# Order of the products and weight refills inside one expert step of a two-layer-plus-one transformer kernel on one core

## The chip, the cores and the metric

The kernel runs on one core of one Trainium2 chip. The metric is the device time of that core in microseconds (us), the median over runs.

## What is computed

Three transformer layers over 256 tokens of width 1024, in fp32: two layers of a first block and one of a second. Each layer has a mixer (attention and linear-recurrence variants) and a hierarchical mixture of experts (MoE): a group is picked for each token, two experts in it, and every expert is a gated feed-forward. The change stands in the MoE part alone, whose rule in the reference is

```python
for e in range(N_EXPERTS):                       # 32 experts
    hid = jax.nn.silu(t @ w_gate[e]) * (t @ w_up[e])      # w1, w3: 1024 x 512
    out = out + combine[:, e:e + 1] * (hid @ w_down[e])   # w2: 512 x 1024
```

`combine` is zero for an expert that a token did not pick. Each of the matrices w1 (gate), w3 (up) and w2 (down) of one expert is 2 MB of fp32, and a layer has 32 x 3 of them, 192 MB.

## The kernel before

`expert_stage` (L151) builds one MoE stage, and the program has three of them, l0_moe, l1_moe and s_moe, each behind a mixer stage. Tokens are sorted by expert, and every expert computes on a window of 64 seats (32 of each of two tile halves). One "round" of the loop does all 32 experts; here one round is enough.

**TensorE (PE).** The function `tensor` issues for each expert e, in program order: `up_first` (L343/L348, product with w1), `turn` (L371, two transposes of the hidden values of expert e-1), `up_second` (L348, product with w3), `scatter` (L406, adds the output of expert e-2 into the accumulators), on odd e `turn_sel` (L395, transposes of the selection weights), and `down` (L385, product of expert e-1 with w2). This order is written by hand in `step` (L428 to L444). The steps 1 to 5 are written out; from expert 6 on they stand in a hardware loop (`Fori(1, E // 6)`), six experts to a turn, and the last two experts are written out after it.

**Other engines.** For expert e, ScalarE (ACT) waits for the w3 product and applies Silu (L573), VectorE (DVE) multiplies (L834) and copies the transposed result from PSUM (L836), the selection transposes (L839) and the output of `down` (L482; in the third stage half of it is copied by ACT and half by DVE, L479). ACT also copies the input window of expert e+2 into `xw` (L564), in its program order behind Silu.

**Weights.** w1, w3 and w2 each have three buffers ("slots"), 9 x 2 MB. Before a stage starts, the weights of experts 0 to 2 are fetched; w1 of expert 3 goes in two halves of 1 MB into the activations' tiles x and h (`load_spare`, L110), which are free then. SyncE (SP) issues every weight transfer on one queue. `sync` (L214) does it in a fixed order, and each issue is preceded by a wait for the product that read the slot's old content: `refill_w1` (L113, waits for w1_used), `refill_w3` (L116, waits for up_done), `refill_down` (L129, waits for down_done). A wait that isn't met holds everything behind it on SP. In `refill(k, off)` (L248) the order is written by hand; k is the turn of the loop, off the expert in it, and k = 0 is the piece written out ahead of the loop, which refills for experts 3 to 5:

```python
experts 3..5 (k = 0):  w1(4) w3(3) | w1(5) w3(4) w2(3) | w1(6) w3(5) w2(4)
from 6 on (k >= 1):    w3(6) w2(5) w1(7) | w3(7) w2(6) w1(8) | ...
```

w3(4) there waits until the w3 product of expert 1 is done, w2(3) for the w2 product of expert 0, w3(5) and w2(4) for those of experts 2 and 1, w3(6) and w2(5) for those of experts 3 and 2. The refills of the last experts (L263 to L272) are written out after the loop.

Of the kernel before, what the change touches and what calls it, by code (L numbers as in the profile page):

```python
# [150 lines left out]
def expert_stage(nc, stage, experts, x, h, hT, gate1, scale2, shift2, gate2, norm_w, consts, mem, ps, x_banks, turn_banks, following=None, store=None,  # L151
# [58 lines left out]
    def steps(eng):  # L210

        return eng.value_load(nsteps[0:1, 0:1], min_val=1, max_val=ROUNDS)
# [5 lines left out]
    def sync(sp, loads=None):  # L218

        sp.wait_ge(out_made, 4)  # L220
        experts.load_up(sp, 2, 0, 1)
        sp.wait_ge(x_kept, 4)
        experts.load_down(sp, 2, 0, 1)
        sp.wait_ge(rows_ready, TILES)
        sp.wait_ge(placed, 1)
        experts.load_spare(sp, 0, x)
        sp.wait_ge(steps_ready, 1)
        sp.wait_ge(gathered, len(GATHERS))
        experts.load_spare(sp, 1, h)
        rounds = steps(sp)  # L230
        with sp.Fori(0, rounds) as r:
            def refill_w1(k, off):

                early = isinstance(k, int) and k == 0 and off <= experts.SPARE + 3
                sp.wait_ge(w1_used, r * E + k * 6 + (off - 3 if early else off - 2))
                experts.load_w1_of(sp, (off - 1) % 3, k * 6 + off)

            def refill_w3(k, off):

                sp.wait_ge(up_done, r * E + k * 6 + (off - 2))  # L240
                experts.load_w3_of(sp, off % 3, k * 6 + off)

            def refill_down(k, off):

                sp.wait_ge(down_done, r * E + k * 6 + (off - 2))
                experts.load_down_of(sp, off % 3, k * 6 + off)

            def refill(k, off):  # L248

                early = isinstance(k, int) and k == 0  # L250
                if early:
                    refill_w1(k, off + 1)
                refill_w3(k, off)
                if not early or off > 3:
                    refill_down(k, off - 1)
                if not early:
                    refill_w1(k, off + 1)

            for off in range(3, 6):
                refill(0, off)  # L260
            with sp.Fori(1, E // 6) as k:
                for off in range(6):
                    refill(k, off)  # L263
            last = E // 6
            refill_w3(last, 0)
            refill_down(last, -1)
            refill_down(last, 0)
            refill_w1(last, 1)
            sp.wait_ge(up_done, r * E + (E - 3))
            experts.load_last_w3(sp, 1)  # L270
            sp.wait_ge(down_done, r * E + (E - 3))
            experts.load_last_down(sp, 1)  # L272
            with sp.If(rounds > r + 1):

                sp.wait_ge(down_done, r * E + E)
                experts.load_spare(sp, 0, x)
                experts.load_spare(sp, 1, h)
                for slot, u, pair in ((0, 0, 0), (1, 1, 0), (2, 0, 1)):
                    experts.load_up(sp, slot, u, pair)
                    experts.load_down(sp, slot, u, pair)  # L280
        if following is not None:
            for n, freed in zip(range(following.AHEAD), (w1_used, up_done, down_done)):
                sp.wait_ge(freed, rounds * E)
                following.load(sp, n)
        if store is not None:
            sp.wait_ge(xw_ready, rounds * E + 1)
            loads(sp)
            for t in range(TILES):
                for c in range(2):
                    cols = slice(c * 512, (c + 1) * 512)  # L290
                    sp.wait_ge(end_ready, 2 * t + c + 1)
                    sp.dma_start(store[:, t, cols], h[:, t, cols]).then_inc(stored, 16)
            sp.wait_ge(stored, 16 * 2 * TILES)
# [10 lines left out]
    def tensor(pe):  # L304
# [48 lines left out]
        def up_first(e, u, place, fresh=False):  # L353

            slot, nth = place
            pe.wait_ge(xw_ready, e + 1)
            if not fresh:
                pe.wait_ge(hm_ready, e - 1)
            if slot is None:
                up(spare, H1[u], experts.spare_landed, w1_used, u, nth)  # L360
            else:
                up([experts.slots[slot][0][:, c] for c in range(DC)], H1[u], w1_landed[slot], w1_used, u, nth)

        def up_second(u, slot, nth, ahead=None):
            up([experts.slots[slot][1][:, c] for c in range(DC)], H3[u], w3_landed[slot], up_done, u, nth, ahead)
# [8 lines left out]
        def down(e, slot, nth, fresh=False, ahead=None):  # L374

            pe.wait_ge(hT_copied, e + 1)
            if not fresh:
                for c in y_copied:
                    pe.wait_ge(c, e)
            pe.wait_ge(w2_landed[slot] if ahead is None else experts.spare_landed, (nth if ahead is None else ahead) * 16)  # L380
            for k in range(4):
                if ahead is not None and k == 2:
                    pe.wait_ge(w2_landed[slot], nth * 16)
                for half in range(2):
                    m = nc.tensor.matmul(bank_Y[64 * half:64 * half + 64, :],  # L385
                                         hTs[:, k % 2, (k // 2) * 64:(k // 2) * 64 + 64],
                                         experts.slots[slot][2][:, k, half * 512:half * 512 + 512],
                                         start=(k == 0), stop=(k == 3), skip_group_check=True)
            m.then_inc(down_done, 1)
# [22 lines left out]
        with pe.Fori(0, rounds) as r:  # L412
            base = r * E

            def turn_of(k, off):

                return off % 3, r * experts.LOADS[off % 3] + k * 2 + (off // 3 + 1)

            def first_of(k, off):

                if isinstance(k, int) and k * 6 + off == experts.SPARE:
                    return None, r * 3 + 2
                slot = off if isinstance(k, int) and k * 6 + off < experts.SPARE else (off - 1) % 3
                nth = 1 if isinstance(k, int) and k * 6 + off < experts.SPARE else k * 2 + ((off + 2) // 3)
                return slot, r * experts.LOADS_W1[slot] + nth

            def step(k, off):

                e, first = base + (k * 6 + off), isinstance(k, int) and k == 0
                slot, nth = turn_of(k, off)  # L430
                before = turn_of(k, off - 1) if off else turn_of(k - 1, 5)
                u, second = off % 2, first and off == 1
                q = r * PAIRS + (k * 3 + off // 2)
                up_first(e, u, first_of(k, off), second)
                if u == 0:
                    pe.wait_ge(selT_copied, q)
                turn(e - 1)
                up_second(u, slot, nth)
                if not second:
                    scatter(e - 2, u, q - 1)  # L440
                if u == 1:
                    pe.wait_ge(hT_copied, e)
                    turn_sel(q)
                down(e - 1, *before, second)  # L444

            up_first(base, 0, first_of(0, 0), True)
            up_second(0, *turn_of(0, 0))
            for off in range(1, 6):
                step(0, off)
            with pe.Fori(1, E // 6) as k:  # L450
                for off in range(6):
                    step(k, off)
            last, q, end = E // 6, r * PAIRS + (PAIRS - 1), base + (E - 1)
            up_first(end - 1, 0, first_of(last, 0))
            pe.wait_ge(selT_copied, q)
            turn(end - 2)
            up_second(0, *turn_of(last, 0))
            down(end - 2, *turn_of(last - 1, 5))
            turn(end - 1)
            scatter(end - 3, 0, q - 1)  # L460
            scatter(end - 2, 1, q - 1)
            pe.wait_ge(hT_copied, end)
            turn_sel(q)
            down(end - 1, *turn_of(last, 0))
            up_first(end, 1, first_of(last, 1))
            up_second(1, *turn_of(last, 1), r + 5)
            scatter(end - 1, 0, q)
            turn(end)
            down(end, *turn_of(last, 1), False, r * 3 + 3)
            scatter(end, 1, q)  # L470
# [415 lines left out]
    def under_way(pool):  # L886
# [3 lines left out]
        for signal in (down_done, silu_done, hT_copied):  # L890
            pool.wait_ge(signal, 1)

    return sync, tensor, scalar, vector, out_made, under_way


# [3435 lines left out]
```

## Time and profile before

| what | value |
|---|---|
| median of 3 runs | 2014.53 us (2013.28 to 2018.7) |
| the profiled execution | 2012.33 us, span 2010.6 us |
| PE matmul busy | 1878.9 us (93% of the span) |
| PE weight loads busy | 938.8 us (47%) |
| DVE / ACT busy | 502.9 us (25%) / 361.8 us (18%) |
| moved by DMA | 727.07 MB, mean 362 GB/s |
| granted TensorE clock | 0.993 of full speed |

The profiled execution is one of the program's executions, 2.2 us shorter than the median. Its span is what the views are measured in; 1.7 us lie around it. Busy shares are averages over six stages with different limits; the rows for single stretches stand below. Times in rows are us from the start of the span; a matmul row's "x16" counts instructions, and what stands in square brackets is how long the engine was idle before the row and what released it. "PEld" is the weight load of TensorE, "SPq" the issue of a transfer by SP.

### The profile page before, as it was taken

How to read it: one execution, taken by the hardware profiler on the slowest of the kernel's cores; microseconds unless marked ns; L12 is line 12 of the kernel's file. 1: busy time of each engine (PE TensorE's matmuls, PEld its weight loads, DVE VectorE, ACT ScalarE, POOL GpSimd, SP SyncE). 2: the span in 40 equal slices, each digit the busy share in tenths (PEclk: the TensorE clock that was granted, in tenths of full speed). 3: DMA queues.
4: the chain of work that ended last, by engine and by line, in shares of the span. 5: the costliest groups of instructions: out<-in, count | busy, mean ns of one | idle time of the engine just before them, and what ended most of it. 6: DMA issues, size and time to landing. Idle time of an engine off the chain costs nothing. (4 is left out here: it accounts for less than half of the span.)

```text
span 2010.6 us, 29251 instructions
## 1 busy us (share of the span) xinstructions
PE 1878.9 (93%) x11670; PEld 938.8 (47%) x11670; DVE 502.9 (25%) x1201; ACT 361.8 (18%) x804; POOL 3.1 (0%) x7
## 2 busy tenths in 40 slices
PE   6999999998888999999998888999999999998887
PEld 3444544444444345544444444455545544444443
DVE  1345311111111333511111111324544211111112
ACT  2332200000000232310000000224322111111111
POOL 0000000000000000000000000000000000000000
PEclk9999999999999899999999999999999999999999
DMA  9979999999999885899999999842238999999997
GB/s 355 313 264 349 423 426 426 427 428 428 428 428 416 297 288 197 355 427 426 427 428 428 428 428 427 284 156 96 85 126 342 419 426 427 427 428 428 428 428 304
DMA packets 117842, 727.07 MB, mean 362 GB/s; under 512 B 19471, under 2 KB 25978, under 8 KB 79754
## 3 DMA queue, kind: packets, MB, share of 16 engines
q1 hardware_dynamic: 116472, 725.26, 88.9%
q10 hardware_dynamic: 1298, 0.78, 0.2%
q8 instruction: 54, 0.88, 0.2%
q14 instruction: 18, 0.15, 0.0%
HBM read 724.17 MB, written 1.84 MB: 361 GB/s over the span
## 5 line engine op out<-in xcount | busy, mean ns | idle before, releaser
L348 PE MATMUL psum<-arena,norm_w 128*64 128x256 f32 x6048 | 722.4, 390 | 73.8 <-DMA arena<-in_moe_w_dram 46.7
L348 PEld LDWEIGHTS psum<-arena,norm_w 128*64 128x64 f32 x6048 | 419.9, 134 | 374.5 <-DMA arena<-in_moe_w_dram 68.2
L385 PE MATMUL psum<-arena,hT 128*64 128x512 f32 x1536 | 350.8, 598 | 6.4 <-DMA arena<-in_moe_w_dram 2.4
L573 ACT ACTIVATE hT<-psum 128x256 f32<-128x256 f32 x96 | 36.9, 384 | 994.8 <-PE psum L348 994.8
L385 PEld LDWEIGHTS psum<-arena,hT 128*64 128x64 f32 x1536 | 105.4, 136 | 210.3 <-issue 205.5
L2462 PE MATMUL psum<-arena,hT 128*128 128x512 f32 (+1 forms) x352 | 152.5, 582 | 0.4 <-DVE hT L2822 0.4
L482 DVE TENSOR_TENSOR hT<-psum,arena 128x512 f32<-128x512 f32 x64 | 44.3, 692 | 332.5 <-PE psum L385 332.5
L836 DVE COPY hT<-psum 128x256 f32<-128x256 f32 x96 | 40.8, 425 | 327.4 <-PE psum L371 327.4
L406 PE MATMUL psum<-hT 32*128 32x512 f32 x768 | 108.6, 638 | 2.4 <-DVE hT L482 1.6
L2462 PEld LDWEIGHTS psum<-arena,hT 128*128 128x128 f32 x352 | 64.3, 190 | 67.0 <-issue 63.9
L564 ACT COPY norm_w<-arena 128x256 f32 x192 | 78.7, 410 | 69.7 <-issue 69.5
L3817 PE MATMUL psum<-arena,hT 128*128 128x512 f32 x192 | 86.5, 605 | 0.9 <-DVE hT L4141 0.9
L839 DVE COPY hT<-psum 128x256 f32<-128x256 f32 x48 | 20.4, 425 | 231.2 <-PE psum L395 231.2
L3219 PE MATMUL psum<-arena,hT 128*128 128x512 f32 (+1 forms) x160 | 66.1, 568 | 1.6 <-PEq L1105 1.6
L479 DVE COPY hT<-psum 64x512 f32<-64x512 f32 x32 | 22.2, 695 | 166.1 <-PE psum L385 166.1
L3817 PEld LDWEIGHTS psum<-arena,hT 128*128 128x128 f32 x192 | 36.3, 194 | 46.3 <-issue 46.3
L371 PE MATMUL psum<-const_ident,hT 128*128 128x128 f32 x192 | 48.5, 334 | 3.5 <-DVE hT L834 3.5
L371 PEld LDWEIGHTS psum<-const_ident,hT 128*128 128x128 f32 x192 | 30.3, 207 | 44.8 <-issue 36.5
L406 PEld LDWEIGHTS psum<-hT 32*128 32x128 f32 x768 | 30.3, 183 | 42.0 <-issue 36.6
L757 DVE TENSOR_SCALAR arena<-const_iota,arena 128x64 f32<-128x64 f32 x204 | 49.7, 309 | 0.1
L834 DVE TENSOR_TENSOR hT<-hT,psum 128x256 f32<-128x256 f32 x96 | 39.8, 415 | 32.9 <-ACT hT L573 32.0
L3219 PEld LDWEIGHTS psum<-arena,hT 128*128 128x128 f32 x160 | 30.3, 193 | 32.6 <-issue 31.2
(438 smaller groups left out, 1200.4 us busy)
## 6 DMA issues: line engine op xcount, KB each, us to landing
arena<-in_moe_w_dram SPq DMA_DIRECT2D x186, 2048.0 KB, 32.3
arena<-in_w_gate_dram SPq DMA_DIRECT2D x31, 2048.0 KB, 30.1
arena<-in_w_up_dram SPq DMA_DIRECT2D x31, 2048.0 KB, 28.7
arena<-in_w_down_dram SPq DMA_DIRECT2D x31, 2048.0 KB, 30.5
arena<-in_ada_w_dram SPq DMA_DIRECT2D x24, 2048.0 KB, 15.3
arena<-in_w_in_dram SPq DMA_DIRECT2D x10, 2048.0 KB, 8.5
arena<-in_odd_w_in_dram SPq DMA_DIRECT2D x6, 2048.0 KB, 10.8
arena<-in_even_w_in_dram SPq DMA_DIRECT2D x4, 2048.0 KB, 18.9
```

The costliest lines, as they stand in the source:

```text
L348: m = nc.tensor.matmul(out[64 * half:64 * half + 64, :].rearrange("p (q c) -> p q c", c=2), xw[:, u, c, :], w[c].rearrange("p (q half c) - ...
L371: m = nc.tensor.transpose(HT[:, c, :], hm[:, c::2], ident[:, :])
L385: m = nc.tensor.matmul(bank_Y[64 * half:64 * half + 64, :], hTs[:, k % 2, (k // 2) * 64:(k // 2) * 64 + 64], experts.slots[slot][2][:, k, ...
L406: nc.tensor.matmul(bank_acc[2 * t + half][:, :], selT[rows, u, :], y[rows, u, :], start=False, stop=False, skip_group_check=True).then_inc ...
L482: return nc.vector.tensor_tensor(y[:, u, :], bank_Y, gate2[:, 0:512], ALU.mult)
L564: m = nc.scalar.copy(xw[:, u, :, t * SEATS:(t + 1) * SEATS], sorted_x[:, :, t, bass.ds(start, SEATS)])
L757: m = nc.vector.tensor_scalar(at, iota[:, 0:SEATS].unsqueeze(1).to_broadcast([P, 2, SEATS]), slots[:, t, bass.ds(g, 1)], comb[:, t, bass.d ...
L834: nc.vector.tensor_tensor(hm, sil, H3[u], ALU.mult).then_inc(hm_ready, 1)
L836: nc.vector.tensor_copy(hTs, HT).then_inc(hT_copied, 1)
L2462: m = nc.tensor.matmul(banks[t][:, 0:width], hT[:, k, t * P:(t + 1) * P], ring.tile(n, DC, width)[:, k, :], start=(k == 0), stop=(k == DC ...
L3219: m = nc.tensor.matmul(side_bank("P", n, t)[:, 0:width], hT[:, k, t * P:(t + 1) * P], blocks.tile(("P", n))[:, k, :], start=(k == 0), stop ...
L3817: m = nc.tensor.matmul(side_bank("P", n, t), hT[:, c, t * P:(t + 1) * P], ring.tile(n, DC, 512)[:, c, :], start=(c == 0), stop=(c == DC - 1))
```

## The change

In `step` the w3 product moves from behind `turn` to the end of the step, so scatter (expert e-2), the selection transposes and down (expert e-1) come ahead of it. In `refill`, for k >= 1 only, w2 of expert off-1 is refilled ahead of w3 of expert off. The refills ahead of the loop (k = 0) and those after it, and the last two experts of TensorE, stay as they were. Three lines are added to the file ahead of them, so L348 in the kernel before is L351 in the changed one, and so on.

```diff
@@ refill(k, off)
                 early = isinstance(k, int) and k == 0
                 if early:
                     refill_w1(k, off + 1)
-                refill_w3(k, off)
+                if early:
+                    refill_w3(k, off)
                 if not early or off > 3:
                     refill_down(k, off - 1)
+                if not early:
+                    refill_w3(k, off)
                 if not early:
                     refill_w1(k, off + 1)
@@ step(k, off)
                 turn(e - 1)
-                up_second(u, slot, nth)
                 if not second:
                     scatter(e - 2, u, q - 1)
                 if u == 1:
                     pe.wait_ge(hT_copied, e)
                     turn_sel(q)
                 down(e - 1, *before, second)
+                up_second(u, slot, nth)
```

**TensorE, step of expert 1, written out ahead of the loop in the first stage.** Names behind "waits" are semaphores: w1_landed, w3_landed and w2_landed are a slot's transfers, hm the product of DVE, hT_copied its copy. Before:

```order
L348 MATMUL psum<-arena,norm_w 64x256 [waits l0_moe_w1_landed1]
L348 MATMUL psum<-arena,norm_w 64x256 x15
L371 MATMUL psum<-const_ident,hT 128x128 [waits l0_moe_hm]
L371 MATMUL psum<-const_ident,hT 128x128
L348 MATMUL psum<-arena,norm_w 64x256 [waits l0_moe_w3_landed1]
L348 MATMUL psum<-arena,norm_w 64x256 x15
L393 ISA [waits l0_moe_hT_copied]
L395 MATMUL psum<-const_ident,arena 128x128 [waits l0_moe_selw_built]
L395 MATMUL psum<-const_ident,arena 128x128
L385 MATMUL psum<-arena,hT 64x512 [waits l0_moe_w2_landed0,l0_moe_hT_copied]
L385 MATMUL psum<-arena,hT 64x512 x7
```

and with the change:

```order
L351 MATMUL psum<-arena,norm_w 64x256 [waits l0_moe_w1_landed1]
L351 MATMUL psum<-arena,norm_w 64x256 x15
L374 MATMUL psum<-const_ident,hT 128x128 [waits l0_moe_hm]
L374 MATMUL psum<-const_ident,hT 128x128
L396 ISA [waits l0_moe_hT_copied]
L398 MATMUL psum<-const_ident,arena 128x128 [waits l0_moe_selw_built]
L398 MATMUL psum<-const_ident,arena 128x128
L388 MATMUL psum<-arena,hT 64x512 [waits l0_moe_w2_landed0,l0_moe_hT_copied]
L388 MATMUL psum<-arena,hT 64x512 x7
L351 MATMUL psum<-arena,norm_w 64x256 [waits l0_moe_w3_landed1]
L351 MATMUL psum<-arena,norm_w 64x256 x15
```

The sixteen instructions of the w3 product (behind the w3_landed wait) moved from between the transposes and the hT_copied wait to behind the w2 product.

**SyncE, end of the piece ahead of the loop and start of the loop in the first stage.** l0_moe_up is up_done. Before:

```order
L113 DMA arena<-in_moe_w_dram 128x4096 [waits l0_moe_w1_used]
L116 DMA arena<-in_moe_w_dram 128x4096 [waits l0_moe_up]
L129 DMA arena<-in_moe_w_dram 128x4096 [waits l0_moe_down]
L261 UNCONDITIONAL_BRANCH
L261 ISA
L116 ISA [waits l0_moe_up]
L116 DMA arena<-in_moe_w_dram 128x4096
L245 REGISTER_ALU
L129 ISA [waits l0_moe_down]
L129 DMA arena<-in_moe_w_dram 128x4096
```

and with the change:

```order
L113 DMA arena<-in_moe_w_dram 128x4096 [waits l0_moe_w1_used]
L116 DMA arena<-in_moe_w_dram 128x4096 [waits l0_moe_up]
L129 DMA arena<-in_moe_w_dram 128x4096 [waits l0_moe_down]
L264 UNCONDITIONAL_BRANCH
L264 ISA
L129 ISA [waits l0_moe_down]
L129 DMA arena<-in_moe_w_dram 128x4096
L240 REGISTER_ALU
L116 ISA [waits l0_moe_up]
L116 DMA arena<-in_moe_w_dram 128x4096
```

Ahead of the loop the rows are the same; behind the branch the w2 transfer (L129) and its wait now stand ahead of the w3 transfer (L116).

## Rows read from the trace of the kernel before

**Rows 1.** The page: DMA share and rate in 40 equal slices.
```profile
DMA  9979999999999885899999999842238999999997
GB/s 355 313 264 349 423 426 426 427 428 428 428 428 416 297 288 197 355 427 426 427 428 428 428 428 427 284 156 96 85 126 342 419 426 427 427 428 428 428 428 304
```

**Rows 2.** Busy time by stretch, first and third stage, with DMA share and GB/s.
```profile
core 0: us, PE busy (x) PEld busy (x) DVE busy (x) ACT busy (x) POOL busy (x), PEclk, DMA share, GB/s
219.00:424.00 205.00, 204.92 (x1480) 101.88 (x1476) 33.45 (x88) 20.46 (x51) 0.00 (x0) 1.00 1.01 426
...
1571.00:1758.00 187.00, 185.07 (x1340) 92.08 (x1336) 31.64 (x79) 26.18 (x59) 0.00 (x0) 1.00 1.01 427
1758.00:1930.00 172.00, 155.85 (x1102) 75.98 (x1100) 26.38 (x66) 21.80 (x49) 0.00 (x0) 1.00 1.01 428
```

**Rows 3.** The chain that ended last, third expert stage: start us, us, what.
```profile
1797.11 40.20 DMA arena<-in_w_up_dram
...
1934.53 40.08 DMA arena<-in_w_down_dram
1974.73 3.67 PE psum L385 x16
```

**Rows 4.** Timeline of the third stage, two late experts and the tail.
```profile
1876.58 3.85 PE L348 MATMUL psum<-arena,norm_w 128*64 128x256 f32 x32 [0.93 <-DMA arena<-in_w_gate_dram]
...
1891.29 3.85 PE L348 MATMUL psum<-arena,norm_w 128*64 128x256 f32 x32 [1.24 <-DMA arena<-in_w_gate_dram]
...
1995.37 3.65 PE L385 MATMUL psum<-arena,hT 128*64 128x512 f32 x16 [0.59 <-DVE hT L836]
```

**Rows 5.** Timeline of the third stage's first experts, from the step of expert 1.
```profile
1575.34 0.51 PE L371 MATMUL psum<-const_ident,hT 128*128 128x128 f32 x2
...
1575.78 3.84 PE L348 MATMUL psum<-arena,norm_w 128*64 128x256 f32 x32
1575.89 0.42 DVE L836 COPY hT<-psum 128x256 f32<-128x256 f32 x1 [3.22 <-PE psum L371]
...
1579.55 0.44 PE L395 MATMUL psum<-const_ident,arena 128*128 128x128 f32 x2
1579.66 0.33 SPq L116 DMA_DIRECT2D arena<-in_w_up_dram  x1
1579.67 0.38 ACT L573 ACTIVATE hT<-psum 128x256 f32<-128x256 f32 x1 [7.46 <-PE psum L348]
...
1579.92 3.65 PE L385 MATMUL psum<-arena,hT 128*64 128x512 f32 x16
...
1585.51 3.84 PE L348 MATMUL psum<-arena,norm_w 128*64 128x256 f32 x32 [1.93 <-ACT norm_w L564]
...
1593.48 1.14 PE L406 MATMUL psum<-hT 32*128 32x512 f32 x8
1593.60 0.33 SPq L116 DMA_DIRECT2D arena<-in_w_up_dram  x1
```

**Rows 6.** Issue of w1(4), one transfer alone, to landing: stages 1, 2 and 3.
```profile
arena<-in_moe_w_dram SPq DMA_DIRECT2D x1, 2048.0 KB, 8.9
arena<-in_moe_w_dram SPq DMA_DIRECT2D x1, 2048.0 KB, 8.4
arena<-in_w_gate_dram SPq DMA_DIRECT2D x1, 2048.0 KB, 7.7
```

**Rows 7.** Issue of w3(4), one transfer alone, to landing: stages 1, 2 and 3.
```profile
arena<-in_moe_w_dram SPq DMA_DIRECT2D x1, 2048.0 KB, 13.2
arena<-in_moe_w_dram SPq DMA_DIRECT2D x1, 2048.0 KB, 11.7
arena<-in_w_up_dram SPq DMA_DIRECT2D x1, 2048.0 KB, 10.9
```

**Rows 8.** The third stage's w3(5), alone, from issue to landing.
```profile
arena<-in_w_up_dram SPq DMA_DIRECT2D x1, 2048.0 KB, 12.9
```

**Rows 9.** DMA rate around the third stage's w1(4), issued at 1568.20.
```profile
1568.00:1570.00 2.00, 2.00 (x20) 1.31 (x18) 0.32 (x2) 0.00 (x0) 0.00 (x0) 1.00 1.03 311
```

## The prediction

> **What bounds the kernel now.** I read the page first. TensorE is 93% busy, which looks like the bound, but the line of DMA rates says otherwise for three long stretches: 426 to 428 GB/s in slice after slice, in the expert stages, and much less between them [rows 1]. The busy times by stretch settle which it is [rows 2]. Each expert stage has two phases. In the first, PE is busy all the time (204.92 of 205 us, first stage) and in the second it isn't (155.85 of 172, third stage), and the DMA share is 1.01 and the rate 426 to 428 GB/s in both. So the 16 DMA engines never rest inside a stage, whoever else does. In the first phase PE eats the weights that were fetched ahead, faster than new ones come; then it has caught up and waits for landings.
>
> The chain of waits shows the same from the end: 40.20 us of one w3 transfer, later 40.08 us of a w2 transfer, then PE work [rows 3]. 40 us from issue to landing is eight transfers queued at one time, since one of 2.097 MB takes 2.097 MB / 428 GB/s = 4.90 us. The late expert steps start 14.71 us apart (1876.58 to 1891.29) [rows 4], three transfers at 4.90. A stage therefore ends at: start of the stream of weights, plus bytes over 428 GB/s, plus any time in which the stream was dry, plus the tail behind the last landings. PE's order inside a step enters by the dry time and the tail alone.
>
> **The steady loop: nothing.** The change adds and removes no instruction and no byte. On SP the refills of the loop stood as w3, w2, w1 and PE used them as w3, w2, w1. Now both read w2, w3, w1. In both kernels the waits of SP come true in the order in which SP reaches them, so none holds up another. The queue keeps its eight transfers, and a shift of one product by 4 us is covered by 40 us. PE idles about as much as before, since landings stay 4.90 us apart and its products still take some 3.8 us. I cost this at 0; the cover is the full queue, and without it each delayed refill would cost its delay.
>
> Could the new order make bubbles on PE? The w2 product needs the DVE copy of the transposes. Before, a w3 product of 3.84 us lay between. Now the scatter does, 1.14 us by its row, and the copy is done 0.55 + 0.42 = 0.97 us after the transposes start at 1575.34 (copy at 1575.89) [rows 5], which is 0.46 us behind their end by the time the next product starts (1575.78, plus 0.53). So scatter covers it in every step but that of expert 1, which has no scatter. Silu and the multiplication now run beside the next w1 product, 3.8 us for about 1 us of work. I take 0 here too. And since the products of one expert sum to 3.84 + 0.44 + 3.77 + 1.14 + 3.65 = 12.84 us [rows 5] against 14.7 of the stream, up to 1.8 us of bubbles per step would only fill PE's slack.
>
> **The tail: nothing.** The last two experts on PE and the last refills on SP stand as before. The w2 landing at 1974.73 starts an unbroken PE chain in the tail [rows 3], and the last w2 product starts at 1995.37 released by DVE [rows 4]. In the changed kernel only w2(28) and w3(29) swap places ahead of that; w1(30) and all behind it land at the same moments.
>
> **The start of each stage: a loss.** Here the queue is short, and here SP's order was not changed while PE's was. SP waits for the w3 product of expert 1 before it issues w3(4), and w2(3) stands behind it. That product now comes after the w2 product of expert 0. Step by step in the third stage [rows 5]: transposes start at 1575.34, the copy ends at 1576.31, PE passes the wait at about 1576.4, selection transposes 0.37 (1579.55 to 1579.92), w2 product 3.65, w3 product 3.77 (1575.78 to 1579.55): end at 1584.15. Before, w3(4) was issued at 1579.66. So it goes 4.5 us later. w2(3) behind it goes at once; before, it went when the w2 product ended at 1583.57, so it is about 1 us late and stands behind w3(4) anyway.
>
> Does the stream run dry? Before, w3(4) landed 13.2, 11.7 and 10.9 us after its issue in the three stages [rows 7]. Issued 4.5 us later and landing at the same moment would leave 8.7, 7.2 and 6.4 us. What a 2 MB transfer needs with little in front of it is shown by w1(4), the first refill of each stage: 8.9, 8.4 and 7.7 us [rows 6], the 7.7 with the stream at 311 GB/s for two microseconds [rows 9], so that one was close to dry and the middle one dry. I take 8.0, between the two that had least in front. The stream then loses 0 (8.7 is enough), 0.8 and 1.6 us: **2.4 us** in all, and since the stream bounds each stage to its end, none of it is given back. With 7.7 the loss is 0.5 + 1.3 = 1.8 us; with 8.9 it is 0.2 + 1.7 + 2.5 = 4.4 us. Less than 0 is excluded by rows 2: there was no dry time to win.
>
> The Trainium skill, "DMA: Bandwidth & Descriptors", section "Anatomy of one DMA", gives a fixed 2.0 us plus bytes over 436 GB/s, as an estimate 6.8 us for 2 MB. By that only the third stage would lose, 0.4 us. The trace's transfers with least in front took 7.7 us or more, so I do not follow it, but the fixed part on that page holds the receipt after the last byte, which costs the stream nothing, so the truth may lie lower than mine.
>
> The next late issue is w3(5), behind the w3 product of expert 2. In the third stage its step starts when ACT has copied the window: before at 1585.51, 1.94 us after the w2 product that ACT waited for; now that chain begins behind the w3 product and Silu, 1584.15 + 0.38 + 1.94 = 1586.5. Then 3.77 + 0.44 + 1.14 + 3.65 + 3.77 us bring it to 1599.3, against 1593.60 before [rows 5]. It landed 12.9 us after issue [rows 8], at 1606.5; with the 1.6 us lost already that is 1608.1, 8.8 us after the new issue: enough. w2(4) stands right behind it, so it lands behind it. Behind the branch the new SP order asks for w2(5) first, and the w2 product of expert 2 is done ahead of its w3 product, so from there on the queue grows again. In stages 1 and 2 the same points have some 1 to 2 us more.
>
> **Sum.** 2012.33 + 2.4 = 2014.7 us for an execution like the profiled one, which was 2.2 us below the median. For the median: 2014.53 + 2.4 = **2016.9 us**, 0.12% more. About 0.3% (6.0 us) is what a measurement of this kernel tells from no change, so this is "the same".
>
> **Rivals.** (a) *No dry time worth the name*: 0 to 0.4 us, because the engines start on a queued transfer sooner than landing times suggest. For it: rows 9 show only a dip at a lag of 7.7. Against: stage 3 would be left with 6.4. Time 2014.9. (b) *Slower*: the first refills have too little in front of them. Place: w3(4) and w3(5) in each stage. If the delay of w3(4) hit a queue already empty, it would cost 3 x 4.5 = 13.5 us, 2028.0. It would decide (over 6 us) if a transfer needed 9.5 us of lag: losses 0.8 + 2.3 + 3.1 = 6.2. Against: w1(4) made do with 7.7 to 8.9. (c) *Faster*: the w2 transfer lands one place (4.90 us) sooner relative to PE's need, and the PE chain of the tail starts sooner, up to 3 x 4.9 = 14.7 us, 1999.8. For it: the chain of waits has exactly that landing, w2, in front of the tail [rows 3]. Against: it is a transfer of the tail, whose order stays, and the stream itself ends where it ended. (d) The change doing nothing at all in the loop is part of my forecast, not a rival.
>
> **How the numbers follow.** My forecast (a loss of 1 to 4.4 us) gets 0.62, (a) 0.20, both within 0.3%. (b) gets 0.11, (c) 0.07. So faster 0.07, same 0.82, slower 0.11. The range must reach from (a), less the spread of medians, to the upper bound of the forecast with that spread: 2014.5 less some 2.5 gives 2012; 2014.5 + 4.4 + 2.6 gives 2021.5. It leaves out most of (b) and (c), under 2 in 10.
>
> **What would show it.** In the profile after: the rate stays at 426 to 428 GB/s in the loop, the late steps are 14.7 us apart, and the w2 product stands between scatter and w3 product without idle time. w3(4) is issued 4.5 us later behind w1(5) than before, with a dip in the DMA rate of the second and third stage some 1 to 2 us long, none in the first, and 6.4 to 8.7 us (8.0 where it dips) from issue to landing. It would be wrong if the late steps were not 14.7 us apart, if a dip were longer than 3 us, if w3(5) or a refill in the loop found the queue dry, or if a stage's end moved against its stream's start by more than the dips.

## The result, and the profile after

| | before | changed |
|---|---|---|
| median (9 runs each) | 2016.25 us | 2021.43 us |
| range | 2012.83 to 2018.7 | 2016.45 to 2024.79 |
| ratio | | 1.0028, 95% interval 1.0019 to 1.0037 |
| profiled execution, span | 2010.6 us | 2014.7 us |
| mean granted clock, profiled | 0.993 | 0.992 |

The changed kernel is slower: the medians differ by 5.2 us, the ratio is 0.28% (3.8 to 7.5 us by its interval). I had forecast 2.4 us more, as a loss too small to tell. The measurement tells it from zero, and it is a little over twice the size. Of the 4.5 us between the forecast time of 2016.9 and the measured 2021.43, 1.7 us are not of the change: over nine runs the median of the kernel before is 2016.25 us, over the three that I had it was 2014.53. The profiled execution is the fastest of the nine runs of the changed kernel, so the traces differ by 4.1 us and not by 5.2.

The page of the changed kernel, the lines of DMA share and rate, that answer to [rows 1]:

```profile
DMA  9979999999999975899999999742238999999997
GB/s 358 310 272 354 409 426 426 428 427 428 428 427 410 302 287 201 358 410 426 426 428 428 427 428 427 276 164 88 84 126 357 401 424 426 428 428 427 428 428 300
```

Inside the stages the plateau is as high as before. Its left edges are lower: 409 instead of 423 in the first stage, 410 for 427 in the second, 401 for 419 in the third. The loss is at the starts.

The busy times by stretch, in the late phase of the first and third stage (columns as in [rows 2]), and the chain that ended last, to be held against [rows 3]:

```profile
424.00:590.00 166.00, 145.92 (x1030) 70.23 (x1028) 25.23 (x64) 14.38 (x36) 0.00 (x0) 1.00 1.01 428
1758.00:1930.00 172.00, 152.98 (x1084) 73.40 (x1080) 25.06 (x61) 20.20 (x48) 0.00 (x0) 1.00 1.01 428
```

```profile
1846.34 3.87 PE psum L351 x32
1850.36 40.06 DMA arena<-in_w_up_dram
1890.47 3.87 PE psum L351 x32
...
1938.94 39.75 DMA arena<-in_w_down_dram
1978.82 3.67 PE psum L388 x16
```

The late phase is untouched: 428 GB/s, eight transfers in flight (40 us), three experts in 1890.47 - 1846.34 = 44.13 us, 14.71 each. Now the starts, by the same view: the two to four microseconds around and behind the issue of w3(4), in the three stages of the changed kernel, each with the stretch behind it.

```profile
234.00:238.00 4.00, 1.84 (x16) 1.18 (x18) 0.42 (x1) 1.99 (x5) 0.00 (x0) 1.00 0.89 295
238.00:259.00 21.00, 21.00 (x148) 10.03 (x146) 3.96 (x10) 1.21 (x3) 0.00 (x0) 1.00 1.01 419
...
859.00:862.00 3.00, 1.05 (x10) 0.62 (x10) 0.42 (x1) 1.60 (x4) 0.00 (x0) 1.00 0.77 273
862.00:880.00 18.00, 18.00 (x134) 8.90 (x130) 2.74 (x7) 1.62 (x4) 0.00 (x0) 1.00 1.01 415
...
1586.00:1588.00 2.00, 0.06 (x2) 0.00 (x0) 0.42 (x1) 1.57 (x4) 0.00 (x0) 1.00 0.81 221
1588.00:1612.00 24.00, 23.99 (x172) 12.03 (x174) 3.98 (x10) 2.50 (x6) 0.00 (x0) 1.00 1.00 419
```

and the same stretches of the kernel before:

```profile
234.00:238.00 4.00, 4.00 (x35) 2.17 (x31) 1.02 (x2) 0.00 (x0) 0.00 (x0) 1.00 1.04 444
...
859.00:862.00 3.00, 3.00 (x30) 1.83 (x28) 0.94 (x2) 0.00 (x0) 0.00 (x0) 1.00 1.00 426
...
1586.00:1588.00 2.00, 2.00 (x20) 1.25 (x18) 0.00 (x0) 0.58 (x2) 0.00 (x0) 1.00 0.99 426
```

Measured in bytes, the dips miss (428 - 295) x 4 / 428 = 1.2 us, 1.1 us and 1.0 us of stream. The stretches behind them, at 415 to 419 GB/s, had 423 to 426 in the kernel before and miss another 0.2 to 0.5 us each. There is a dip in all three stages; the first should have had none. The first column after the length is PE: it idles in just these stretches too. The timeline of the changed kernel's first stage shows both sides:

```profile
214.14 11.11 PE L351 MATMUL psum<-arena,norm_w 128*64 128x256 f32 x96 [1.55 <-issue]
...
226.64 3.65 PE L388 MATMUL psum<-arena,hT 128*64 128x512 f32 x16
...
230.13 3.81 PE L351 MATMUL psum<-arena,norm_w 128*64 128x256 f32 x32
...
233.98 0.33 SPq L116 DMA_DIRECT2D arena<-in_moe_w_dram  x1
...
235.70 0.40 ACT L567 COPY norm_w<-arena 128x256 f32 x1 [0.60 <-issue]
236.16 3.85 PE L351 MATMUL psum<-arena,norm_w 128*64 128x256 f32 x32 [2.23 <-ACT norm_w L567]
```

and the two lines of the kernel before that these are held against, the stage's first product and the issue of w3(4):

```profile
215.09 11.10 PE L348 MATMUL psum<-arena,norm_w 128*64 128x256 f32 x96 [1.55 <-issue]
...
230.44 0.33 SPq L116 DMA_DIRECT2D arena<-in_moe_w_dram  x1
```

In the changed kernel the w2 product of expert 0 comes first, then the w3 product of expert 1, then the issue of w3(4). It comes 3.5 us later than before on the clock of the trace, and 4.5 us later against the stage's own start (19.84 us behind it, before 15.35). And the w1 product of expert 2 waits 2.23 us for ACT's window. The late w3(4), asked for alone (issue to landing, stages 1, 2 and 3), in place of [rows 7]:

```profile
arena<-in_moe_w_dram SPq DMA_DIRECT2D x1, 2048.0 KB, 10.2
arena<-in_moe_w_dram SPq DMA_DIRECT2D x1, 2048.0 KB, 9.6
arena<-in_w_up_dram SPq DMA_DIRECT2D x1, 2048.0 KB, 8.3
```

**Stage by stage.** A stage's length, from the start of its first w1 product to that of its last w1 or w3 instruction, is free of what happens between stages, which varies by up to 4 us from kernel to kernel (192.9 to 196.7 us between the first two). It went from 429.6, 429.2 and 428.6 us to 432.3, 430.2 and 430.7: +2.7, +1.0 and +2.1, together 5.8 us. The medians differ by 5.2 us and these two executions as wholes by 4.1, since 1.7 us less went by outside the stages here. A stage also moves where nothing at its start was changed (the first from 429.6 to 428.8 us in e5 below), so the sum of the three is safer than any one of them. I give this measure for all runs below.

One more reading shows what ends a stage. The last w1 refill of a stage (w1(31)) landed 421.3, 420.8 and 420.1 us behind the stage's start before, and 424.0, 421.9 and 422.2 in the changed kernel: 2.7, 1.0 and 2.1 us later, which is the growth of the stages. From that landing to the end of the stage it is 8.3, 8.3 and 8.5 us in both. So the loss is all in the stream of weights. For the third stage, issue and time to landing of w1(31), before and then changed:

```profile
1949.43 0.37 SPq L113 DMA_DIRECT2D arena<-in_w_gate_dram  x1
arena<-in_w_gate_dram SPq DMA_DIRECT2D x1, 2048.0 KB, 35.0
...
1948.92 0.37 SPq L113 DMA_DIRECT2D arena<-in_w_gate_dram  x1
arena<-in_w_gate_dram SPq DMA_DIRECT2D x1, 2048.0 KB, 39.6
```

### The profile page after: what moved, and what is told of

It reads as the page before. It is cut to its first block and busy times, and to the rows that moved or that the text cites. A ratio compares the mean times of both kernels' runs of the same rounds, so it can differ in the third digit from the quotient of the medians.

```text
span 2014.7 us, 29251 instructions
## 1 busy us (share of the span) xinstructions
PE 1874.6 (93%) x11670; PEld 936.4 (46%) x11670; DVE 508.0 (25%) x1201; ACT 358.7 (18%) x804; POOL 3.1 (0%) x7
## 5 line engine op out<-in xcount | busy, mean ns | idle before, releaser
L351 PE MATMUL psum<-arena,norm_w 128*64 128x256 f32 x6048 | 714.3, 389 | 84.9 <-DMA arena<-in_moe_w_dram 49.9
L351 PEld LDWEIGHTS psum<-arena,norm_w 128*64 128x64 f32 x6048 | 419.2, 134 | 407.3 <-DMA arena<-in_moe_w_dram 82.7
L482 DVE COPY hT<-psum 64x512 f32<-64x512 f32 x32 | 22.2, 695 | 108.4 <-PE psum L388 108.4
## 6 DMA issues: line engine op xcount, KB each, us to landing
arena<-in_odd_w_in_dram SPq DMA_DIRECT2D x6, 2048.0 KB, 10.1
```

What stands on the lines that cost most here:

```text
L351: m = nc.tensor.matmul(out[64 * half:64 * half + 64, :].rearrange("p (q c) -> p q c", c=2), xw[:, u, c, :], w[c].rearrange("p (q half c) - ...
```

## The experiments

The theories. **A**: the whole loss is the stream of weights, dry at the start of each stage because the refills there are issued late; dry time is never given back. **B**: the new order of products costs TensorE something in every step. **C**: the new order of landings costs something in the loop. **D**, added after the first runs: the idle time of TensorE in the step of expert 1 matters as well. All times are differences of medians to the runs of before on the same chip: 2016.25 us for the changed kernel, 2014.0 to 2014.7 us for e1 to e10. The changed kernel has 9 runs, e2 6, e3 5, e6 2, the others 11.

| kernel | difference, us | ratio, 95% interval | stage lengths, us |
|---|---|---|---|
| changed kernel | +5.2 | 1.0019 to 1.0037 | 432.3, 430.2, 430.7 |
| e1: before, w3(4) 4 us late | +5.0 | 1.0016 to 1.0034 | 430.9, 431.3, 429.6 |
| e2: SyncE's change alone | +11.1 | 1.0039 to 1.0065 | 431.6, 433.3, 434.1 |
| e3: TensorE's change alone | +16.1 | 1.0066 to 1.0092 | 436.1, 432.5, 434.3 |
| e4: changed, w2 first in all refills | +2.7 | 1.0006 to 1.0023 | 430.5, 429.5, 430.6 |
| e5: changed, new order from expert 3 on | -1.2 | 0.9987 to 1.0007 | 428.8, 429.2, 429.8 |
| e6: before, w3(4) 12 to 14 us late | +25.8 | 1.0109 to 1.0146 | 436.6, 436.7, 438.9 |
| e7: e4 with the early window | -2.1 | 0.9983 to 1.0001 | 429.3, 429.1, 429.6 |
| e8: before with the early window | -0.7 | 0.9989 to 1.0007 | 429.3, 429.3, 428.4 |
| e9: changed, with the early window | +3.0 | 1.0008 to 1.0026 | 430.1, 430.6, 429.3 |
| e10: e7 with w1(4) in halves | -1.2 | 0.9984 to 1.0002 | 429.4, 428.0, 428.6 |

**e1, the late refill alone.**

```diff
 def refill_w3(k, off):
     sp.wait_ge(up_done, r * E + k * 6 + (off - 2))
+    if isinstance(k, int) and k == 0 and off == 4:
+        sp.wait_ge(down_done, r * E + 1)
```

> The kernel before, with one wait added on SyncE: w3(4) is issued only when the w2 product of expert 0 is done too, about 4 us later than before; no other order is touched. Theory A (the whole loss is a weight stream that runs dry at the start of each stage because w3(4) is issued late): nearly the loss of the changed kernel, 3 to 5 us over before, with a dip of the DMA rate some 5 to 8 us after w1(5) is issued in each stage. Theory B (the loss is on TensorE: bubbles of the new order of products): 0 us. Theory C (the loss comes from the order of landings in the loop): 0 us.

Measured +5.0 us. TensorE's order is that of before in every step, and yet the whole loss is there. B and C as the cause fall, unless they add something that A hides. The same places as above, in the three stages of e1:

```profile
234.00:240.00 6.00, 6.00 (x54) 3.54 (x50) 0.83 (x3) 0.00 (x0) 0.00 (x0) 1.00 1.01 425
860.00:864.00 4.00, 4.00 (x34) 2.32 (x32) 0.53 (x2) 0.00 (x0) 0.00 (x0) 1.00 0.90 307
1587.00:1590.00 3.00, 1.32 (x12) 0.90 (x14) 0.90 (x2) 1.96 (x5) 0.00 (x0) 1.00 0.84 268
```

The dip was expected in every stage and is missing in the first. In this execution the stream stood further back at that stage's start: w1(5), ahead of w3(4), landed 24.0 us behind it and not 22.6 as before. So w3(4) still had enough in front. The 1.3 us by which the first stage grew fit that later place of the stream, and not a dip.

**e2, SyncE's order alone.** The first hunk of the change without the second.

> The kernel before with the change of SyncE's order alone (w2 ahead of w3 from the loop on). Theory A: w3(4) is on time, but w2(5) now waits for the w2 product of expert 2 and w3(6) stands behind it, which leaves 5 us of lead in the third stage and over 8 in the others: 2 to 3 us over before. Theory B: 0. Theory C: as much as the changed kernel, 5 us over before.

Measured +11.1 us, four to five times what A had said. The window view of e2, start of the third stage, where w2(5) holds up w3(6):

```profile
1600.00:1616.00 16.00, 16.00 (x120) 7.73 (x118) 1.67 (x4) 2.70 (x7) 0.00 (x0) 1.00 1.00 425
1616.00:1622.00 6.00, 6.00 (x42) 2.75 (x40) 2.30 (x7) 0.86 (x2) 0.00 (x0) 1.00 0.58 178
```

Six microseconds at 178 GB/s miss 3.5 us, in the stage that grew by 5.5. The other stages, for which 8 us of lead had seemed enough, grew by 2.0 and 4.1. The stream explains less than half of it. w1(31) landed 0.3, 0.8 and 3.8 us later than before, together 4.9 of the 11.6 us, and from there to the end of the stage it was 10.0, 11.6 and 10.1 us instead of 8.3, 8.3 and 8.5. The other 6.6 us are TensorE behind the stream, and e2 is the only run that has them. The chain that ended last shows it, third stage:

```profile
1936.93 35.12 DMA arena<-in_w_up_dram
1972.09 3.84 PE psum L351 x32
...
1988.78 3.46 PE psum L388 x16
```

Before, that w2 product was released by its own landing, at 1974.73. Here w2 lands ahead of w3 but is still used behind it, so TensorE waits for a w3 landing and then has 16.7 us of products in one piece in front of that w2 product. This part was in none of the theories: C had it for the new order of landings as such, and e5 below has that order without the loss. Whether the mismatch of the two orders makes it stays open: e3 below has the opposite mismatch, and there its stages end 8.5 to 8.7 us behind w1(31), only 0.6 us more in all.

**e3, TensorE's order alone.** The second hunk without the first.

> The kernel before with the change of TensorE's order alone; SyncE refills w3 ahead of w2 throughout. Theory A: the late w3(4) of the changed kernel plus a late w3(6) with w2(5) behind it, some 6 us of lead in the third stage and 8 in the others: 7 to 9 us over before, 2 to 3 over the changed kernel. Theory B: as the changed kernel, 5 us over before. Theory C: 0.

Measured +16.1 us, where A had said 7 to 9. Behind the dip at w3(4), the third stage has two more, at w3(5), issued at 1611.26, and at w3(6) with w2(5) behind it, issued at 1624.14:

```profile
1611.00:1614.00 3.00, 3.00 (x29) 1.83 (x26) 0.42 (x1) 1.68 (x4) 0.00 (x0) 1.00 0.74 213
1614.00:1622.00 8.00, 8.00 (x54) 3.46 (x52) 2.43 (x7) 0.00 (x0) 0.00 (x0) 1.00 1.01 424
1622.00:1627.00 5.00, 5.00 (x48) 3.05 (x46) 0.42 (x1) 1.69 (x4) 0.00 (x0) 1.00 0.60 184
```

As A had said, the late pair of w3(6) and w2(5) costs on top of the first. The dip at w3(5) was in no expectation; the w1 product of expert 2 took 5.45 us instead of 3.85 in this stage, which e4 takes up. All of this loss is stream: w1(31) landed 15.0 us later in the three stages together, of 15.6 us of growth. The two halves of the change cost 11 and 16 us alone and 5 together: in each, SyncE waits in another order than TensorE releases, and together they agree again, everywhere but in the refills ahead of the loop.

**e4, agreement ahead of the loop too.** SyncE's refill order without the case for k = 0:

```diff
-if early:
-    refill_w3(k, off)
 if not early or off > 3:
     refill_down(k, off - 1)
-if not early:
-    refill_w3(k, off)
+refill_w3(k, off)
```

> The changed kernel, with SyncE's new order (w2 ahead of w3) also in the refills ahead of the loop: w2(3) is issued when the w2 product of expert 0 ends, about 1 us later than w3(4) was before, and w3(4) behind it with the next landing place. Theory A: the loss is gone, within 1 us of before. Theory B: as the changed kernel, 5 us over before. Theory C: 5 us over before or more.

Measured +2.7 us, half of the loss gone and half left; A had said within 1. What is left was found in its trace, third stage. First the timeline, then the windows around it (the last three numbers of a window row: granted clock, DMA share, GB/s):

```profile
1584.53 0.33 SPq L116 DMA_DIRECT2D arena<-in_w_up_dram  x1
...
1586.42 5.45 PE L348 MATMUL psum<-arena,norm_w 128*64 128x256 f32 x32 [1.94 <-ACT norm_w L564]
```

```profile
1588.00:1590.00 2.00, 2.00 (x13) 1.12 (x11) 0.00 (x0) 0.00 (x0) 0.00 (x0) 0.50 1.00 426
...
1609.00:1612.00 3.00, 3.00 (x26) 1.67 (x24) 0.69 (x1) 0.00 (x0) 0.00 (x0) 1.00 0.73 218
```

PE idled 1.94 us for the window, the granted clock fell to 0.50 (1.2 GHz) for 3.4 us, and the w1 product of expert 2 took 5.45 us instead of 3.85, in the first and the third stage. With the 1.9 to 2.2 us of the wait itself, w1(6) is issued 4.0, 2.1 and 3.7 us later in the three stages than in e7 below, which has neither, and the stream runs dry at a later refill (218 GB/s at 1609 to 1612). In the profiled execution of the changed kernel the clock held at that place; in this one it didn't.

**e5, the old order where the queue is short.** TensorE's steps of experts 1 and 2 as before, everything else as changed.

```diff
 turn(e - 1)
+if first and off < 3:
+    up_second(u, slot, nth)
 ...
 down(e - 1, *before, second)
-up_second(u, slot, nth)
+if not (first and off < 3):
+    up_second(u, slot, nth)
```

> The changed kernel, but TensorE's steps of experts 1 and 2 keep the old order of products, so w3(4) and w3(5) are issued when they were before; from expert 3 on everything is the new order. Theory A (the loss lies in the first refills of each stage alone): within 1 us of before, no dip of the DMA rate behind w3(4). Theory B (the new order costs TensorE something in every step, or the new landing order does): as the changed kernel, 5 us over before.

Measured -1.2 us, interval around 1. So 27 of the 29 steps that the change touches, and all landings of the loop, are in the new order and cost nothing that can be told: the interval runs from -2.6 to +1.4 us, and what B and C cost lies within it. No dip stands at w3(4). The third stage grew by 1.2 us all the same, and it has a dip at w2(5), the first refill of the loop:

```profile
1606.00:1610.00 4.00, 4.00 (x34) 2.23 (x32) 0.69 (x1) 0.00 (x0) 0.00 (x0) 1.00 0.84 266
```

As in e4, the w1 product of expert 2 took 5.44 us there, at half clock behind 1.93 us of idle time.

**e6, a larger dose.**

```diff
-sp.wait_ge(up_done, r * E + k * 6 + (off - 2))
+late = isinstance(k, int) and k == 0 and off == 4
+sp.wait_ge(up_done, r * E + k * 6 + (off - 1 if late else off - 2))
```

> The kernel before with w3(4) held until the w3 product of expert 2 is done, 14 us later than before instead of 4 to 4.5. Theory A, with 8.3 to 10.2 us from issue to landing for a transfer that finds the queue about dry (as the changed kernel shows) and 13.2, 11.7 and 10.9 us of lead before: 10.3 + 11.8 + 12.6 = 35 us over before (31 to 37), the whole delay less the lead, in each stage. A theory in which later slack of the stage gives part of it back: under 20.

Measured +25.8 us (2 runs), below the 31 to 37 of A. The delay of 14 us holds for the third stage alone; in the first two the w3 product of expert 2 comes 11.8 us later, a slip of mine. w3(4), alone, from issue to landing in stages 1, 2 and 3, and the window of the dry stream in the third:

```profile
arena<-in_moe_w_dram SPq DMA_DIRECT2D x1, 2048.0 KB, 8.6
arena<-in_moe_w_dram SPq DMA_DIRECT2D x1, 2048.0 KB, 8.6
arena<-in_w_up_dram SPq DMA_DIRECT2D x1, 2048.0 KB, 7.6
```

```profile
1601.00:1611.00 10.00, 8.98 (x74) 5.05 (x74) 0.70 (x2) 2.01 (x6) 0.00 (x0) 1.00 0.02 7
```

The transfer also took less than the 9.5 us that are in A's sum, taken between the 8.3 and 10.2 of the changed kernel. With the delays and the 8.6, 8.6 and 7.6 us of this run, A's sum (delay plus time to landing, less the time to landing before) gives 11.8 + 8.6 - 13.2 = 7.2, 8.7 and 13.9 + 7.6 - 10.9 = 10.6, together 26.5: measured 25.8, and the stages grew by 7.0, 7.5 and 10.3. So the landing of w3(4), late by that sum, is passed on to the end of the stage, and nothing of a 26 us loss is given back.

**e7 and e8, the early window.** ACT copies the window of expert 2 ahead of the Silu of expert 1; e7 on e4, e8 on the kernel before.

```diff
 hidden(r * E, 0, True)
+window(0, r * E + 2)
 hidden(r * E + 1, 1)
 result(r * E, 0)
-for u in range(2):
-    window(u, r * E + (2 + u))
+window(1, r * E + 3)
```

> The previous kernel with w2 ahead of w3 in all refills (2.7 us over before), and ScalarE copies the window of expert 2 ahead of the Silu of expert 1, so that TensorE does not idle 1.94 us after the w3 product of expert 1. Theory D (what is left of the loss is that idle time and the halved TensorE clock behind it, 1.6 us on the w1 product of expert 2 in stages 1 and 3, which make w3(5) and w2(5) late): the clock stays at 1.00 there, w1(6) is issued 3 us sooner, and the time is within 1 us of before. Theory A alone, with a lead too short in any case: 2 to 3 us over before as without the copy moved.

> The kernel before with the same early copy of the window and nothing else, as a control: its stages are bound by the stream and their refills are on time, so starting the w1 product of expert 2 1.9 us sooner in the third stage is worth 0, within 1 us of before.

e7: -2.1 us, 4.8 us under e4, the lowest of all, though its interval (0.9983 to 1.0001) just holds 1. The comparison crosses two chips, each with its own runs of before; by the two intervals it is some 2 to 7 us. Its trace, same place as that of e4:

```profile
1579.09 7.43 PE L348 MATMUL psum<-arena,norm_w 128*64 128x256 f32 x64
```

```profile
1587.00:1591.00 4.00, 4.00 (x22) 1.26 (x24) 0.42 (x1) 0.00 (x0) 0.00 (x0) 1.00 1.02 426
1591.00:1612.00 21.00, 21.00 (x166) 11.11 (x162) 3.97 (x10) 3.37 (x8) 0.00 (x0) 1.00 1.00 426
```

The w3 product of expert 1 and the w1 product of expert 2 run as one block of 64 instructions, the clock stays at 1.00 and the stream at 426. e8, the control, is at zero: where refills are on time, a sooner start of TensorE buys nothing. How the 4.8 us divide between the wait and the clock wasn't separated.

**e9, the early window on the changed kernel.**

> The changed kernel with the early copy of the window alone; SyncE's refills ahead of the loop keep their old order, so w3(4) still waits for the w3 product of expert 1. Theory A (the late w3(4) sets the loss): it is not touched, the loss stays at 4 to 5 us over before. Theory D (TensorE's idle time and clock in the step of expert 1 set it): within 1 us of before.

Measured +3.0 us, between the two, nearer to A: with w3(4) as late as in the changed kernel, most of the loss stays. The 2.2 us under the changed kernel are not told from zero, since the two intervals (1.0008 to 1.0026 and 1.0019 to 1.0037) overlap.

**e10, w1(4) in halves.** SyncE fetches the first half of w1(4) as soon as TensorE has used half of expert 0's w1. The place in `refill_w1`; the rest of the edit counts the landings of the halves and signals the used half:

```diff
+if early and off == 4:
+    sp.wait_ge(w1_half, r + 2)
+    experts.load_w1_half(sp, 0, 4, 0)
+    sp.wait_ge(w1_used, r * E + 1)
+    experts.load_w1_half(sp, 0, 4, 1)
+    return
```

> The kernel with w2 ahead of w3 in all refills and the early window (2.1 us under its runs of before), in which w1(4) is fetched in two halves, the first as soon as TensorE has used the first half of expert 0's w1. Theory A (a dry stream at the start of a stage is never given back, so dry time taken out is gained): w1(4) lands 7 to 8.8 us behind the transfer ahead of it in the second stage and 5 to 7.5 in the third; it should land up to 1.8 us sooner in the second and 0 to 1.8 in the third: 1 to 3 us under the kernel without the split, 3 to 5 under before. If the stages do not pass on their stream's start: 0.

Measured -1.2 us, where 3 to 5 us under before were expected: no gain over e7 that can be told. In its second stage w1(4)'s second half landed at 854.82, but w3(3), still released by the w3 product of expert 0, then landed 6.3 us later instead of 4.9: the dry time moved to the next refill, and only a part was gained (428.0 us for the second stage against 429.1). The expectation had looked at one transfer and not at the one behind it.

## Why the prediction was right or wrong

**Right.** *The bound and the steady loop*: the late phase is the same to 0.01 us per expert, and e5 finds no price of the new order in the loop. *The tail*: 17.7 us from the last w1 or w3 instruction to the end, in both traces. *The mechanism of the start*: w3(4) was issued 4.5 us later on the stage's own clock, as forecast; e1 shows that this alone makes the loss, e6 that a late landing is passed on whole. *The start of the step of expert 2*: forecast 1586.5 - 1564.31 = 22.2 us behind the stage's start in the third stage, measured 1588.01 - 1566.28 = 21.7.

**Wrong.** The step that failed is "I take 8.0, between the two that had least in front", the time that w3(4) needs from issue to landing, and with it the sum of 2.4 us. I took it from w1(4), one transfer per stage, and called 8.7 us in the first stage "enough". Measured, w3(4) took 10.2, 9.6 and 8.3 us. The same sum with these, 4.5 + 10.2 - 13.2 and so on, gives 1.5 + 2.4 + 1.9 = 5.8 us. The total is that of the stages; stage by stage they grew by 2.7, 1.0 and 2.1 us instead of the forecast 0, 0.8 and 1.6. Two of the signs that I had named failed with it: there is a dip in the first stage, and w3(4) took more than 8.7 us in two stages.

Why 8.0 was too little shows when the landing is taken apart. The trace has 16 landing events for each of these transfers, and "landed" is the last of them. From issue to the first event w3(4) took 7.0, 6.8 and 6.7 us in the changed kernel and 6.9 us in each stage of e6, where the queue was wholly empty: the same. Its last event came 3.3, 2.8 and 1.6 us behind the first, in e6 1.7, 1.7 and 0.7. And the first event of w1(5), ahead of it, came 20.6 to 20.7 us behind the stage's start, only 0.8 us behind the issue of w3(4) at 19.8, though its last came at 22.0, 22.0 and 23.2. By first events w3(4) came 6.1, 6.0 and 6.0 us behind w1(5) instead of the 4.9 of all three stages before: 1.2, 1.1 and 1.1 us of dry stream, which is what the dips in the rate show. So the dip is nearly the same in each stage. The differences of lead that I computed with (13.2, 11.7, 10.9) are differences in the last events: from issue to the first event it was 10.6, 10.2 and 10.2 us before. Why the last events spread wider in one stage than in another was not tested.

The lead of before also rests on one execution. Over the twelve kernels profiled, w1(5)'s last event came 22.0 to 24.0 us behind the first stage's start and 21.4 to 23.2 behind the third's, so the margin by last events varies by some 2 us, and one trace can't give it to 0.5.

What the forecast left out altogether is the effect of TensorE's idle time on the refills behind it. "Enough" for w3(5) held in the profiled execution: in the first and the third stage it landed 5.0 and 4.9 us behind the transfer ahead of it. But I had the wait for ACT's window in the sum for w3(5) alone, and read TensorE's idle time as free because TensorE isn't the bound. In some executions half the granted clock followed it, and wait and clock together delayed the releases behind it. e4 against e7 puts this at some 5 us where the refills are in the new order throughout. For the changed kernel e9 gives 2.2 us, not told from zero.

Of the rivals, (b) was the nearest in kind, first refills with too little in front of them; its full size (13.5 us) is not reached. (a) and (c) did not happen.

The estimate of 6.8 us for a 2 MB transfer by the Trainium skill ("DMA: Bandwidth & Descriptors", section "Anatomy of one DMA") came out further off than my 8.0: the empty queue took 7.6 to 8.6 us here, and by 6.8 the loss would have been 0.4 us. The page gives its fit for transfers issued by GpSimd, which I had left out; these are issued by SyncE.

## What to carry to other kernels

When a stream of loads is the bound, the order of work on the engines is free wherever the queue is deep (e5; e2, with loads landing in another order than they are used, is the exception), and costs the part of the delay that exceeds the lead wherever the queue is short: look at the first refills behind each start, one by one, with the lead that each has left, counted to the first part of the load ahead to land and not to the last. An in-order queue of waits must stand in the order in which its releases come true; if the consumer's order is changed, change the refill order in every piece of the code, the one ahead of the loop first. If two halves of a change are worth 11 and 16 us alone and 5 together, they are not costs that add, but one agreement that is broken and mended.

## What the runs showed of the hardware that I had not expected

A 2 MB load into an empty queue lands 7.6 to 8.6 us after its issue (e6); one into a queue about to run dry took 8.3 to 10.2 us (changed kernel). To the first of its 16 landing events both take 6.7 to 7.0 us; the difference is the spread of the events, 0.7 to 1.7 us against 1.6 to 3.3. In eleven of the twelve kernels a stage ended 8.3 to 8.7 us after its last w1 refill had landed, whatever went before; in e2 it was 10.0 to 11.6 us. TensorE's idle time of 1.94 us, in the midst of dense work, was followed by 3.4 us at a granted clock of 0.50 in some executions (e4, 5.45 us for a product of 3.85; e3 and e5 too) and in others not (changed kernel, 1588.01, 3.85 us). In e2 and e3, where TensorE's idle time falls together in one piece of about 2.2 us per expert, the mean granted clock of the whole execution was 0.977 against 0.993 before, and the late phase still kept its 427 to 428 GB/s.
